# Input pieces without a sample column, one weight split moved ahead of the row squares, and 36 idle products in an eight-core decoder layer

### Which function is being tuned?

```python
def rms_norm(x, g):
    return x * lax.rsqrt(jnp.mean(x * x, axis=-1, keepdims=True) + RMS_EPS) * g

def prompt_layer(x, mem, w, layer):
    h = rms_norm(x, g_norm) @ w_in
    qa, ka, va, za, qkv_b, zb, qm, zm, gates = jnp.split(h, IN_SPLIT_POINTS, axis=-1)
    o_a = diff_attend(qa, ka, va, ...)            # 4 heads, two softmax maps each, ALiBi
    o_b = dilated_combine(three dilated windows)  # (128,1), (512,4), (2048,16), 4 heads each
    mem_kv = rms_norm(mem, g_mem) @ w_mem_kv
    o_m = memory_attend(qm, mem_kv)               # 256 memory tokens
    p_a = (o_a * silu(za)) @ w_proj_a             # p_b and p_m likewise
    g = jax.nn.sigmoid(gates)
    return x + (g0 * p_a + g1 * p_b + g2 * p_m) @ w_out
```

### What was edited?

The diff does three things. First, the sample column and the column of zeros behind it leave the array `x_ka`: a row of it goes from 1026 to 1024 numbers, and a transfer that takes two k tiles of one partition from 8208 to 8192 bytes in one piece. The sample row is loaded with the gains, as 8 more columns, and its high and low parts are made by VectorE in two small operations. Second, in ORDER the split of va's second half (`H3`, `L3`) goes ahead of `NXO` and `NX`, the squares of the rows of x. Third, TensorE gets 36 idle products of a 128 x 128 matrix of ones with itself, 8 ahead of `turn_ka`, 9 ahead of `SA2`, 12 ahead of `turn_ob` and 7 ahead of `turn_m0`; nothing reads their result. They stand before the wait of that step for its data.

```diff
-XC = SEQ + 2
-XK = XC + CW
+XK = SEQ + CW
...
-KA6 XS H2 NXO L2
-KA7 NX LAM L3 RT
-va.0 H3 stat_t Vka.3 Vka.0
+KA6 XS H2 L2 H3
+KA7 NXO L3 NX LAM RT
+va.0 stat_t Vka.3 Vka.0
...
-            sp.dma_start(gcol, ins["gains"]).then_inc(s_g, 16)
-            sp.dma_start(x_raw[:, 0, :], ins["x_ka"][:, 0, 0:XC]).then_inc(s_xk[0], 16)
-            sp.dma_start(ka_raw[:, 0, :], ins["x_ka"][:, 0, XC:XK]).then_inc(s_k0, 16)
+            sp.dma_start(gains_and_sample, ins["gains"]).then_inc(s_g, 16)
+            sp.dma_start(x_raw[:, 0, :], ins["x_ka"][:, 0, 0:SEQ]).then_inc(s_xk[0], 16)
+            sp.dma_start(ka_raw[:, 0, :], ins["x_ka"][:, 0, SEQ:XK]).then_inc(s_k0, 16)
...
+            def idle_products(bank, n):
+
+                for _ in range(n):
+                    pe.matmul(bank[:, 0:128], ones[:, :], ones[:, :], start=True, stop=True)
+
...
                 elif s == "turn_ka":
+                    idle_products(pt_bank, 8)
                     pe.wait_ge(*evacuated("ka", 3))
...
                 elif s == "SA2":
+                    use_misc(s)
+                    idle_products(misc, 9)
                     pe.wait_ge(s_sc, 1)
-                    use_misc(s)
...
                 elif s == "turn_ob":
+                    pe.wait_ge(s_te, 8)
+                    idle_products(pt_bank, 12)
                     pe.wait_ge(s_oz, 2)
...
                     n = int(s[-1])
+                    if n == 0:
+                        idle_products(pt_bank, 7)
                     pe.wait_ge(s_mix, n + 1)
...
-                    link(dve.tensor_tensor(xs, x_raw[:, :, SEQ], gcol[:, 0:KT], ALU.mult))
-                    for to, of in ((xoh, xh), (xol, xl)):
-                        dve.tensor_copy(to[:, :, 0:OWN], of[:, :, OWN0:OWN0 + OWN].bitcast(f32))
-                        dve.tensor_copy(to[:, :, SROW:ROWS], of[:, :, SEQ:SEQ + 1].bitcast(f32)).then_inc(s_own, 1)
+                    link(dve.tensor_tensor(xs, x_sample, gcol[:, 0:KT], ALU.mult))
+                    dve.tensor_copy(xoh[:, :, 0:OWN], xh[:, :, OWN0:OWN0 + OWN].bitcast(f32))
+                    dve.tensor_copy(xol[:, :, 0:OWN], xl[:, :, OWN0:OWN0 + OWN].bitcast(f32))
+                    dve.tensor_copy(xoh[:, :, SROW], xs).then_inc(s_own, 1)
+                    dve.wait_ge(s_own, 1)
+                    dve.tensor_tensor(xol[:, :, SROW], xs, xoh[:, :, SROW].bitcast(f32), ALU.subtract).then_inc(s_own, 1)
```

More of the change, by code:

```diff
@@ L208, in build_kernel @@
         idx = sb("page_rows", [128, 4], i32)
-        xh = sb("xh", [128, KT, XC], f32r, early)
-        xl = sb("xl", [128, KT, XC], f32r, early)
+        xh = sb("xh", [128, KT, SEQ], f32r, early)
+        xl = sb("xl", [128, KT, SEQ], f32r, early)
         early.close()
-        after_x = sb("after_x", [128, 2 * KT * XC])
+        after_x = sb("after_x", [128, 2 * KT * SEQ])
         m_raw = sb("m_raw", [128, KT, NMEM], f32, early)
@@ L241, in build_kernel @@
         xk_raw = after_r[:, :].rearrange("p (k t) -> p k t", k=KT)
-        x_raw, ka_raw = xk_raw[:, :, 0:XC], xk_raw[:, :, XC:XK]
+        x_raw, ka_raw = xk_raw[:, :, 0:SEQ], xk_raw[:, :, SEQ:XK]
         v1 = cut(NT * 256).rearrange("p (t c) -> p t c", t=NT)
@@ L280, in build_kernel @@
         gcol = cut(16)
+        x_sample = cut(KT)
+        gains_and_sample = tiny[:, 0:24]
         xs = cut(KT)
@@ L1484 @@
         in_maps.append({
-            "xo_n": x_own, "pair_rows": x[tok[OWN0:OWN0 + 128]], "x_ka": np.concatenate([turned(np.concatenate([x[tok], xs[c:c + 1], np.zeros_like(xs[c:c + 1])], 0)), ka], 2),
-            "x_rows": rows(x[tok]), "mem_t": turned(mem[order]), "mem_rows": rows(mem[order]), "gains": gains,
+            "xo_n": x_own, "pair_rows": x[tok[OWN0:OWN0 + 128]], "x_ka": np.concatenate([turned(x[tok]), ka], 2),
+            "x_rows": rows(x[tok]), "mem_t": turned(mem[order]), "mem_rows": rows(mem[order]), "gains": np.concatenate([gains, xs[c].reshape(KT, 128).T], 1),
             "weights": weights[2:], "lambdas": lambdas, "g_sub": np.asarray(g_subln), "g_fin": np.asarray(g_final)[None, :],
```

### Where does the old version spend its time?

The page is one execution under the profiler, slowest core; times in us unless marked ns, Lnnn a source line. Parts: engine busy times, 40 slices in busy tenths (PEclk is TensorE's granted clock), DMA queues, the critical chain, the costliest instruction groups (busy, mean ns, idle before and its releaser), DMA issues.

```text
span 249.6 us, 3114 instructions; the slowest of 8 cores (243.3 to 249.6 us)
## 1 busy us (share of the span) xinstructions
PE 228.7 (92%) x1160; PEld 158.8 (64%) x1160; DVE 180.3 (72%) x269; ACT 147.1 (59%) x223; POOL 11.2 (4%) x26
## 2 busy tenths in 40 slices
PE   8969992799999999999998899999999999988991
PEld 8847881578688898867454456665665755754550
DVE  0344891569969969678568797798689779099962
ACT  2433648179467082248744787952867799194452
POOL 4000000000010300000500000000000000000000
PEclk9997999599999999999999999999999999799998
DMA  0757999950197370286899999827488858529301
GB/s 31 258 216 283 326 266 396 313 210 0 53 334 286 137 305 0 45 305 213 272 273 317 340 327 364 340 58 282 141 303 286 314 184 303 198 56 341 152 1 43
DMA packets 9620, 55.35 MB, mean 222 GB/s; under 512 B 1464, under 2 KB 1600, under 8 KB 3846
## 3 DMA queue, kind: packets, MB, share of 16 engines
q1 hardware_dynamic: 8470, 51.88, 60.0%
q0 software_dynamic: 1136, 3.28, 4.2%
HBM read 54.16 MB, written 1.00 MB: 221 GB/s over the span
## 4 chain that ended last, share of the span: by engine, by line
PE 62%; DMA 21%; DVE 5%; SPq 4%; ACT 4%; issue 2%; DVEq 0%; ACTq 0%
PE pj L546 27%; DMA keys_values<-in_x_rows 12%; DMA w_raw<-in_weights 9%; PE scores L546 7%; PE o_a L546 6%; PE o_bm L546 3%; DVE w_lo L1103 3%; ACT w_hi L881 2%; PE o_a L795 2%; SPq L405 2%; PE misc L587 1%; PE misc L632 1%; PE o_a L660 1%; PE o_a L847 1%; PE scores L752 1%
## 5 line engine op out<-in xcount | busy, mean ns | idle before, releaser
L1103 DVE TENSOR_TENSOR w_lo<-w_raw,w_hi 128x1024 fp32r<-128x1024 f32 x80 | 93.9, 1218 | 16.9 <-ACT w_hi L881 16.5
L881 ACT ACTIVATE w_hi<-w_raw 128x1024 fp32r<-128x1024 f32 x80 | 79.6, 1050 | 22.3 <-DMA w_raw<-in_weights 22.2
L546 PE MATMUL pj<-w_hi,xoh 128*65 128x512 f32 x88 | 36.4, 413 | 0.0
L546 PE MATMUL pj<-w_lo,xoh 128*65 128x512 f32 x88 | 34.7, 394 | 0.0
L546 PE MATMUL pj<-w_hi,xol 128*65 128x512 f32 x88 | 34.7, 394 | 0.0
L1220 DVE SCALAR_TENSOR_TENSOR xl<-after_r,tiny,xh 128x514 fp32r<-128x514 f32 x8 | 5.8, 752 | 16.7 <-ACT xh L911 16.7
L546 PEld LDWEIGHTS pj<-w_hi,xoh 128*65 128x65 f32 x88 | 12.0, 136 | 8.6 <-ACT after_r L896 0.9
L546 PEld LDWEIGHTS pj<-w_lo,xoh 128*65 128x65 f32 x88 | 11.9, 135 | 8.4
L546 PEld LDWEIGHTS pj<-w_hi,xol 128*65 128x65 f32 x88 | 12.0, 136 | 7.2 <-issue 0.6
L1121 DVE SCALAR_TENSOR_TENSOR after_r<-w_raw,tiny,after_r 128x512 f32<-128x512 f32 x21 | 15.8, 750 | 0.8
L911 ACT ACTIVATE xh<-after_r,tiny 128x514 fp32r<-128x514 f32 x8 | 5.5, 719 | 14.7 <-DMA after_r<-in_x_ka 14.7
(11 more groups left out here) (359 smaller groups left out, 453.6 us busy)
## 6 DMA issues: line engine op xcount, KB each, us to landing
w_raw<-in_weights SPq DMA_DIRECT2D x40, 1024.0 KB, 7.1
after_r<-in_x_ka SPq DMA_DIRECT2D x3, 1026.0 KB, 15.6
keys_values<-in_x_rows SPq DMA_DIRECT2D x4, 512.0 KB, 29.8
m_raw<-in_mem_t SPq DMA_DIRECT2D x1, 1024.0 KB, 31.0
keys_values<-in_mem_rows SPq DMA_DIRECT2D x1, 1024.0 KB, 10.8
after_r<-in_x_ka SPq DMA_DIRECT2D x1, 513.0 KB, 8.4
keys_values<-in_pair_rows SPq DMA_DIRECT2D x1, 512.0 KB
after_x<-in_cache_mem POOLq DMA_DIRECT2D x1, 512.0 KB, 18.1
```

The costliest lines, as they stand in the source:

```text
L546: last = pe.matmul(to, a, b, start=(kt == 0 and n == 0), stop=(kt == KT - 1 and n == 2))
L881: act.activation(w_hi[:, IN_SLOT[m], a:b, :], src, ACT.Copy).then_inc(s_hi, 1)
L1103: dve.tensor_tensor(w_lo[:, IN_SLOT[m], a:b, :], raw, w_hi[:, IN_SLOT[m], a:b, :].bitcast(f32), ALU.subtract).then_inc(s_lo, 1)
```

### What were the times without the change?

| what | value |
|---|---|
| median of 3 runs | 250.81 us |
| profiled execution, its own time | 251.46 us |
| its span on the slowest core (core 6) | 249.6 us |
| spans of the eight cores | 243.3 to 249.6 us |
| PE (TensorE matmul) busy | 228.7 us, 92% |
| PEld (weight load) busy | 158.8 us, 64% |
| DVE (VectorE) busy | 180.3 us, 72% |
| ACT (ScalarE) busy | 147.1 us, 59% |
| DMA | 9,620 packets, 55.35 MB, mean 222 GB/s |
| packets under 512 B | 1,464 |

### What did the forecast say?

TensorE was taken to bound the kernel nearly everywhere. The sum was 250.8 - 6.6 - 1.5 + 2.5 + 0.5, or about 245.7 us, put at 245.3 us for the clock; range 241 to 249.5 us.

### What happened to the run time?

The kernel now needs 3.4% less time.

The changed kernel takes 0.966 of the time of the kernel before, with an interval of 0.962 to 0.970: 242.0 us against 250.5 us, or 8.5 us less. The two of the changed kernel took 241.64 and 242.30 us.

What follows compares the result with a forecast made beforehand.

Steps and rivals of the forecast that it cites:

- the term for the shorter input pieces: Loads of x, 10 to 20 us: whole pieces may land the last rows earlier; 1.5 us off, with doubt.
- the order of two steps on ScalarE: At va's second half, from 39 us: the split ahead of the squares starts va.1 near 44.2 us, 6.6 us earlier.
- The half clock: Behind the standstill in va: twelve products at half clock; with the split earlier, va.0 ends near 42.0 us at full clock.
- other cores: Sign against the 1.5 us for the pieces: other cores showed a full DMA share with the same pieces.
- The idle products: On TensorE: 36 cost 7.9 us, 3.8 us beyond the waits they stand in; 2.5 us counted as cost.
- all four groups fill the wait at their place: Idle products stand in TensorE waits of 0.9, 1.2, 1.3 and 0.7 us, 4.1 us in all.
- the clock was full there already: At the idle products' places: clock mostly full already, so they give back little.
- Given back behind the stall: Behind the stall in va: VectorE is nearly full and gives back perhaps 0.5 us.
- The strongest way to a slower end: Behind va, VectorE and weight loads let 3 us through, idle products cost 3.8 us: about 252 us; no chance given.

### Why was the prediction right, and which of its terms were off?

The forecast was 245.3 us with a range of 241 to 249.5, and the change gave 242.0 us against 250.5, a ratio of 0.966 [0.962, 0.970] to the kernel before. The direction and the main cause were right; the term for the shorter input pieces was too small by more than half.

**Main cause: the order of two steps on ScalarE.** Before, the split of the second half of the weights of va (the value projection) into a high and a low part stood behind the squares of the rows of x in ScalarE's list. Those squares wait for the last rows of x (40.85 us on the slowest core), so TensorE, which had the first half multiplied at 39 us, stood still for 6.12 us although the weights it needed had only to be split. Then it ran twelve products at the half clock, and va.1 began at 50.81 us. With the order of those steps changed and nothing else, the kernel took 244.2 us against 250.5, 6.3 us less (with its interval, 3.0 to 7.5), and the mean core ended 6.4 us earlier; the prediction had said 6.6. With the order alone put back in the changed kernel, the time was 251.6 us, a ratio of 1.003 [0.999, 1.007]: without it the rest of the change brings nothing to the slowest core. The Trainium skill says that ScalarE's queue is strictly first in, first out (PSUM — Partial Sum Buffer, section Engine vs sequencer instructions). The trace agrees: on the slowest core of the kernel before, the split started at 42.84 us, right behind the last squares and roots:

```profile
40.85 1.06 ACT L951 ACTIVATE keys_values<-keys_values 128x1024 f32<-128x1024 f32 x1 [0.15 <-DMA keys_values<-in_x_rows]
...
42.53 0.29 ACT L961 ACTIVATE tiny<-tiny 1x1 f32<-1x1 f32 x1
42.84 2.00 ACT L881 ACTIVATE w_hi<-w_raw 128x1024 fp32r<-128x1024 f32 x2
```

**The half clock was part of the price of the wait.** The prediction counted it within the 6.6 us, and that was right. In the kernel before the granted clock was 0.50 from 44 to 50 us on the slowest core, which is 1.2 GHz, and twelve products took 5.24 us; at 1.00, 2.4 GHz, the 24 of va.1 behind them took 5.59 us. So the half clock added 2.4 us to the wait of 6.1. The windows of that core (us, busy by engine with instructions, clock, DMA share, GB/s) show TensorE idle before the clock falls:

```profile
40.00:42.00 2.00, 0.00 (x0) 0.00 (x0) 0.00 (x0) 1.85 (x4) 0.00 (x0) 1.00 1.02 416
42.00:44.00 2.00, 0.00 (x0) 0.00 (x0) 0.00 (x1) 1.93 (x5) 0.00 (x0) 0.82 1.03 315
44.00:46.00 2.00, 0.72 (x2) 0.62 (x3) 2.00 (x2) 0.84 (x1) 0.00 (x0) 0.50 1.00 307
46.00:48.00 2.00, 2.00 (x6) 1.52 (x5) 1.40 (x7) 0.00 (x0) 0.00 (x0) 0.50 1.01 315
48.00:50.00 2.00, 2.00 (x6) 1.61 (x5) 0.00 (x0) 0.00 (x0) 0.00 (x0) 0.50 0.98 328
```

With the order alone it stayed at 1.00 from 40 to 50 us on all eight cores. The Trainium skill describes a gate that lets through either half of the clock or all of it (TensorE: Matmul & The Clock Gate, section What's actually happening); the trace has stretches of 2 us at 0.50 and at 1.00, and values between them where the clock changes within a stretch. One trace, that of the changed kernel without its 19 late idle products, has a level besides these two: 0.81 on cores 6 and 7 in every stretch from 212 to 230 us.

**The whole pieces: right in kind, sized wrong.** The input pieces of x went from 8208 to 8192 bytes. The prediction gave this 1.5 us, with doubt, because "other cores" of the kernel before had a full DMA share with the same pieces; it was one, core 4. The new pieces brought about 4 us: with the new order and no idle products, the time went from 244.2 to 240.2 us. In the changed kernel with two unused columns put back, so that a piece is 8208 bytes instead of 8192, all eight cores fell from a DMA share of 0.92 to 1.01 (from 10 to 20 us) to 0.54 to 0.71, and the kernel took 247.8 us. So it was these sixteen bytes, and not the other edits of the input (the kernel that had them back kept the sample row apart). The step that failed was to take the one core with a full share as evidence against the pieces. Seven of eight cores had shown 0.54 to 0.71, and the slowest core, which sets the time, was one of them. The pieces work at two points. TensorE gets its first tiles of x sooner: on the slowest core its waits for ka's high parts fell from 2.7 to 0.8 us, and the clock of 20 to 30 us rose from 0.86 to 1.00. And the last rows of x are there at 35.0 us instead of 40.9, so that `stat_t`, the product that spreads the row norms and the next step that needs them, has little to wait for: 0.5 us on that core, 1.5 at most.

**The idle products: a cost, as forecast, and close in size.** The prediction charged them 2.5 us. Without them the changed kernel took 240.2 us instead of 242.0, so they cost 1.8 us (two executions each). One product cost 0.24 to 0.25 us rather than the 0.22 that the prediction used: the twelve ahead of `turn_ob` took 2.9 us, where the wait that they fill had been 1.3 us. The prediction also let all four groups fill the wait at their place. The nine ahead of `SA2` fill none: that wait is for the bank which they write themselves, TensorE still waits up to 0.9 us for it, and their 2.3 us come on top. The total came out near the forecast all the same, as some later waits shrank: one of 0.9 to 1.3 us for ScalarE, ahead of `SA1`, which four cores had without the products, was gone. The prediction held that the clock was full there already and would give back little, and no gain was seen. From 120 to 130 us three of eight cores had a clock of 0.66 or 0.83 without the products and none with all of them, but one core had 0.83 with the first 17 in place, and with all 36 the clock of core 5 still fell to 0.50 near 202 us, so that its twelve took 4.7 us instead of 2.9. That the products hold the clock up is not shown.

**Given back behind the stall: no more than the 0.5 us that was counted.** From `stat_t` to the first product of the branch projections the mean core took 167.0 us before, 166.8 with the order alone and 167.5 with order and pieces, so neither VectorE nor the weight loads held the earlier TensorE up. The strongest way to a slower end, in which they would let only 3 us of the stall through, did not come about. With the idle products that stretch took 169.5 to 170.7 us.

Taken one after the other, the parts are worth 6.3 us for the order, 4.0 for the pieces, and -1.8 for the idle products. They add up to the 8.5 us by the way they are taken, as each is the difference of two neighbouring kernels (250.5, 244.2, 240.2 and 242.0 us), and so this sum proves nothing. Of the 3.3 us by which the forecast was too high, the pieces make 2.5 and the idle products 0.7. The parts are not independent: with the idle products in, the pieces were worth 5.8 us (247.8 against 242.0) and the order 9.6 us (251.6 against 242.0). Of these 9.6 us, 6.6 are there on the mean core at `stat_t`. The rest was lost mainly on three cores: with the old order two of them waited 1.8 and 3.1 us for the bank ahead of `SA2`, the clock fell, and the nine idle products behind the wait took 3.7 and 2.9 us instead of 2.3; on the third, twelve took 4.7 us instead of 2.9. This accounts for a part. What made the wait for the bank longer on these cores was not found.

### What carries over to other kernels?

In a list that an engine works off in order, look at what stands in front of the step that the critical engine waits for: an operation that waits for a late transfer holds back everything behind it, even work whose data are long there. Price a standstill of TensorE together with the half clock behind it, which here added 2.4 us to 6.1. And idle products meant to keep the clock up take TensorE time of their own, more of it when the clock is low: count them against the wait that they fill, at every place, and see whether they stand before that wait or behind it.

### What did the runs show of the hardware that was not expected?

Sixteen bytes more on a piece of 8192 cost a quarter to a third of the load rate between 10 and 20 us on most cores. With pieces of 8208 bytes, the DMA engines were busy for 0.54 to 0.71 of the time from 10 to 20 us and moved 218 to 248 GB/s, though the loads behind them had been issued by then; with 8192 bytes, in the changed kernel, it was 0.92 to 1.01 and 329 to 337 GB/s. The count of packets was the same, 9,621 in both. The four issues of x pieces also took longer on the queue of SyncE, 4.10 us together instead of 2.71 on core 6. In three traces with the long pieces, 22 of 24 cores showed the low share and two a full one, and in five traces with the short pieces all 40 cores had 0.90 or more. So the low share can be escaped, and what decides that was not found. The sixteen bytes also shift where the pieces start in memory, and no run separates length from start. Which of the 16 engines stood idle could not be seen, so the mechanism stays open.

The clock can fall without a standstill. On core 6 of the kernel before it was 0.74 from 213 to 215 us and 0.50 from 215 to 217 us, where TensorE had no idle time but worked on small products: those of the sample row, with one column of weights, up to 215.4 us, then those of a 128 x 64 weight with 64 columns. On core 1 of the same execution the same products ran at 1.00. In the changed kernel core 5 shows the fall at the same kind of products, to 0.75 from 200 to 202 us and 0.50 from 202 to 206 us, and the twelve idle products that follow there ran mostly at the half clock:

```profile
204.17 4.68 PE L587 MATMUL probs_turned<-ones 128*128 128x128 f32 x24
```
